# ScalarE in place of GpSimd for the second-layer copies, the residual summed in PSUM, and a reordered routing stage

### What does this kernel compute?

```
def first_block(...):
        ...
        h = rms_norm(x, norm2_g[l]) * (1.0 + sc2) + sh2
        x = x + g2 * moe_ffn(h, router_w[l], router_b[l], exp_w1[l], exp_b1[l], exp_w2[l], exp_b2[l])
    return rms_norm(x, final_g)

def moe_ffn(h, router_w, router_b, w1, b1, w2, b2):
    ...
    logits = (xt @ router_w + router_b).astype(jnp.float32)
    top_v, top_e = lax.top_k(logits, TOP_K)
    gate = jax.nn.softmax(top_v, axis=-1)
    ...
        hb = xb @ w1[e] + b1[e]
        g, u = hb[:, :D_EXPERT], hb[:, D_EXPERT:]
        g = jnp.minimum(g, SWIGLU_LIMIT)
        u = jnp.clip(u, -SWIGLU_LIMIT, SWIGLU_LIMIT)
        glu = g * jax.nn.sigmoid(g * SWIGLU_ALPHA)
        return ((u + 1.0) * glu) @ w2[e] + b2[e]
    ...
    out = jnp.zeros((N, D), y.dtype).at[row_tok].add(y * row_w[:, None].astype(y.dtype))
```

### Which lines change?

ScalarE copies the second-layer weights, behind its other work of each expert. VectorE takes over the output copies and multiplies by g2 there; a copy of the second half of g2 on partitions 64 to 127 and the output biases times g2 are made before the router's result is used. Banks 0 to 3 start from the residual by products with the identity, so the passes behind the loop go, and squares and norm read the banks. The select matrix of the first expert is made as soon as the places are known; one output-bias product stands in front of the first gather, the others behind it. The copy of a bias row for a later layer moves from VectorE to ScalarE. Filler matmuls (keep_busy) become fewer.

```diff
 
-
-        @block.gpsimd
-        def _(pool):
-
-            with pool.Fori(1, N_EXP - 1) as e:
-                for j in range(KD // 2):
-                    pool.wait_ge(w2_ahead_in[j], e * 16)
-                    pool.nop(nofuse=True)
-                    pool.wait_ge(w2_used, e * KD + (2 * j + 2 - KD))
-                    pool.nop(nofuse=True)
...
+
+            def fill_second_layer(e):
+
+                for j in range(KD // 2):
+                    act.wait_ge(w2_ahead_in[j], e * 16)
+                    act.nop(nofuse=True)
+                    act.wait_ge(w2_used, e * KD + (2 * j + 2 - KD))
+                    act.activation(w2_pair[j], w2_ahead[j], ACT.Copy).then_inc(w2_in[2 * j], 16)
+
+            with act.Fori(0, N_EXP - 2) as e:
+                expert(e)
+                fill_second_layer(e + 1)
+            with act.Fori(N_EXP - 2, N_EXP) as e:
+                expert(e)
...
             load_roots(0)
+            act.wait_ge(spread_done, N_EXP + 1)
             for i in range(NT):
-                act.wait_ge(moe_out_ready, i + 1)
-                ins = act.activation(z[:, i, :], x_res[:, i, :], ACT.Square, accum_out=sumsq[:, i:i + 1])
+                ins = act.activation(z[:, i, :], psum[:, 1024 * i:1024 * i + 1024], ACT.Square, accum_out=sumsq[:, i:i + 1])
...
-            keep_busy(bank[7], 6)
+            def start_sums(i, half):
+
+                pe.matmul(bank[2 * i + half], ident, x_res[:, i, 512 * half:512 * half + 512], start=True, stop=True)
+
+            empty(pe, n_jobs - 3)
+            start_sums(1, 0)
+            empty(pe, n_jobs - 1)
+            start_sums(0, 0)
+            start_sums(0, 1)
+            start_sums(1, 1)
+            keep_busy(bank[7], 2)
...
-            keep_busy(bank[7], 1)
+            pe.wait_ge(h2T_act, 8)
             pe.wait_ge(chosen_ready, 1)
...
 
+            def output_bias(i, half):
+
+                pe.matmul(bank[2 * i + half], gatesT[0:N_EXP, P * i:P * i + P],
+                          exp_b2[0:N_EXP, 512 * half:512 * half + 512], start=False, stop=True, skip_group_check=True)
+
             pe.wait_ge(gatesT_ready, 1)
-            pe.wait_ge(h2T_act, 8)
-            for i in range(NT):
-                for half in range(2):
-                    pe.matmul(bank[2 * i + half], gatesT[0:N_EXP, P * i:P * i + P],
-                              exp_b2[0:N_EXP, 512 * half:512 * half + 512], start=True, stop=True)
-            pe.wait_ge(route_ready, 1)
+            output_bias(0, 0)
             gather(1)
             slot_info(bank[5], select, info_done)
+            output_bias(0, 1)
             turn_gathered(1)
+            output_bias(1, 0)
+            output_bias(1, 1)
+            pe.wait_ge(route_ready, 1)
...
 
             pe.wait_ge(xgT_ready, N_EXP + 1)
-            keep_busy(bank[7], 9)
-            pe.wait_ge(moe_out_ready, 2)
+            keep_busy(bank[7], TAIL_FILL)
...
                 dve.tensor_copy(id_gate[:, i, 0:N_EXP, 0], ca("token_id")[:, i:i + 1].to_broadcast([P, N_EXP]))
+            dve.wait_ge(router_in, 48)
+            own.add(dve.tensor_tensor(exp_b2[0:N_EXP, :], exp_b2[0:N_EXP, :], g2b[0:N_EXP, :], ALU.mult))
+            dve.tensor_copy(g2b[64:128, 0:512], g2b[64:128, 512:1024])
             dve.wait_ge(logits_done, 1)
 
-            dve.tensor_copy(bias_row[0:8, :], bank[1][0:8, 0:384]).then_inc(bias_row_ready, 1)
...
             chained(dve.tensor_scalar(over_few, counts[:, 0:N_EXP], float(FEW), float(FEW), ALU.is_gt, ALU.mult))
-            dve.tensor_tensor(slot_two[:, :, 0:N_EXP], slot_of[:, :, 0:N_EXP],
-                              over_few.rearrange("p (o e) -> p o e", o=1).to_broadcast([P, NT, N_EXP]), ALU.subtract)
+            chained(dve.tensor_tensor(slot_two[:, :, 0:N_EXP], slot_of[:, :, 0:N_EXP],
+                                      over_few.rearrange("p (o e) -> p o e", o=1).to_broadcast([P, NT, N_EXP]), ALU.subtract))
+            make_select(0, select_ready)
...
+            def further_output(n):
+
+                dve.wait_ge(ov["y"], n)
+                dve.tensor_tensor(y_ov, bank[4], g2b[:, 0:512], ALU.mult).then_inc(ov["y_copied"], 1)
+
+            def main_output(e):
+
+                dve.wait_ge(w2_used, e * KD + KD)
+                dve.tensor_tensor(y_sb, bank[6], g2b[:, 0:512], ALU.mult).then_inc(y_ready, 1)
+
...
-
-            dve.wait_ge(spread_done, N_EXP + 1)
-
-            for i in range(NT):
-                for half in range(2):
-                    part = slice(512 * half, 512 * half + 512)
-                    product = (gate_part, up_part)[half]
-                    ins = dve.tensor_tensor(product, bank[2 * i + half], g2b[:, part], ALU.mult)
-                chained(ins)
-                for half in range(2):
-                    part = slice(512 * half, 512 * half + 512)
-                    ins = dve.tensor_tensor(x_res[:, i, part], x_res[:, i, part], (gate_part, up_part)[half], ALU.add)
-                ins.then_inc(moe_out_ready, 1)
-                dve.wait_ge(moe_out_ready, i + 1)
+                    main_output(e)
 
...
-                    dve.tensor_scalar(z[:, i, part], x_res[:, i, part], rstd[:, i:i + 1], None,
+                    dve.tensor_scalar(z[:, i, part], bank[2 * i + half], rstd[:, i:i + 1], None,
                                       ALU.mult).then_inc(z_normed, 1)
```

More of the change, by code:

```diff
@@ L39 @@
 SLOTS = 64
+TAIL_FILL = 4
 MORE = (256 - SLOTS) // FEW
@@ L693, in program @@
         more_steps = {n: sem("dve_more_" + n) for n in ("clipped", "up_times_gate", "slot_data")}
-        moe_out_ready = sem("moe_out_ready")
         stored = sem("stored")
-        bias_vectors_in, bias_row_ready = sem("bias_vectors_in"), sem("bias_row_ready")
+        bias_vectors_in, bias_row_done, bias_row_ready = (
+            sem("bias_vectors_in"), sem("bias_row_product"), sem("bias_row_ready"))
         bias_stored, bias_in_b, consts_b_in, final_in = (
@@ L920, in _ @@
                 load_panel(q)
-            sp.wait_ge(moe_out_ready, 2)
+            sp.wait_ge(spread_done, N_EXP + 1)
             sp.wait_ge(bias_stored, 32)
@@ L950, in _ @@
             sp.wait_ge(stored, 32)
-        @block.gpsimd
-        def _(pool):
-            with pool.Fori(1, N_EXP - 1) as e:
-                for j in range(KD // 2):
-                    pool.wait_ge(w2_ahead_in[j], e * 16)
-                    pool.nop(nofuse=True)
-                    pool.wait_ge(w2_used, e * KD + (2 * j + 2 - KD))
-                    pool.nop(nofuse=True)
-                    pool.tensor_copy(w2_pair[j], w2_ahead[j]).then_inc(w2_in[2 * j], 16)
         @block.scalar
@@ L1182, in _ @@
                 for k in (2 * q, 2 * q + 1):
-                    act.activation(h2T[:, k, :], bank[2 + q][:, T * (k % 2):T * (k % 2) + T], ACT.Identity,
+                    act.activation(h2T[:, k, :], bank[4 + q][:, T * (k % 2):T * (k % 2) + T], ACT.Identity,
                                    scale=scale2[:, k:k + 1], bias=mod[:, 24 + k:25 + k]).then_inc(h2T_act, 1)
+            act.wait_ge(bias_row_done, 1)
+            act.activation(bias_row[0:8, :], bank[4][0:8, 0:384], ACT.Copy).then_inc(bias_row_ready, 1)
             act.wait_ge(top_ready, 1)
@@ L1193, in _ @@
                     act.wait_ge(x2_turned, 4 + 2 * i + half + 1)
-                    act.activation(h2[:, i, 512 * half:512 * half + 512], bank[2 + 2 * i + half],
+                    act.activation(h2[:, i, 512 * half:512 * half + 512], bank[(4, 5, 7, 6)[2 * i + half]],
                                    ACT.Copy).then_inc(h2T_act, 1)
@@ L1226, in further_turn @@
                                scale=0.5).then_inc(ov["copied"], 1)
-            def further_output(n):
-                act.wait_ge(ov["y"], n)
-                act.activation(y_ov, bank[4], ACT.Copy).then_inc(ov["y_copied"], 1)
             def main_turn(e):
                 gate_and_turn(gate_ready, tanh_ready, hidden_turned, hiddenT_ready, bank[6], e + 1, lambda: copy_gathered(e + 2))
-            def main_output(e):
-                act.wait_ge(w2_used, e * KD + KD)
-                act.activation(y_sb, bank[6], ACT.Copy).then_inc(y_ready, 1)
             def further_pass(n):
@@ L1245, in further_pass @@
                 further_turn(n)
-                further_output(n)
                 act.wait_ge(ov["done"], n)
@@ L1250, in _, with expert @@
             copy_gathered(1)
-            with act.Fori(0, N_EXP) as e:
+            act.wait_ge(route_ready, 1)
+            def expert(e):
                 count = act.value_load(counts_int_i[0:1, bass.ds(e, 1)], min_val=0, max_val=T)
@@ L1262, in _ @@
                     main_turn(e)
-                    further_output(after)
-                    main_output(e)
                     act.wait_ge(ov["done"], after)
@@ L1744, in _ @@
                     for i in range(NT):
-                        ins = pe.transpose(bank[2 + q][:, T * kk + P * i:T * kk + P * i + P],
+                        ins = pe.transpose(bank[4 + q][:, T * kk + P * i:T * kk + P * i + P],
```

(30 more changed lines are left out.)

### What did one profiled run look like?

How to read it: one execution, slowest core, us unless ns; L and a number is a source line. 1 busy time by engine, 2 the same in 40 slices (tenths; PEclk the granted TensorE clock), 3 DMA queues, 4 the chain that set the end, 5 groups by cost and what they waited for, 6 DMA issues and landing times.

```text
span 2163.6 us, 29263 instructions
## 1 busy us (share of the span) xinstructions
PE 1933.4 (89%) x10886; PEld 1107.7 (51%) x10887; DVE 833.4 (39%) x1547; ACT 452.9 (21%) x875; POOL 222.8 (10%) x124
## 2 busy tenths in 40 slices
PE   6999998987899878867777898999999999999997
PEld 3767767521233212211212222476499976648996
DVE  2223233333232331343233413224367744436776
ACT  1322231100011000000000101112345431024543
POOL 0000000012213222222222212000000000000000
PEclk9999998988999999998999999999999999999999
DMA  9244582699999999999999999933276645433652
GB/s 358 100 156 178 206 243 80 249 385 424 424 410 367 425 424 426 426 426 425 425 425 426 426 378 427 382 117 107 49 209 180 190 128 129 136 107 103 189 174 88
DMA packets 189167, 590.98 MB, mean 273 GB/s; under 512 B 10579, under 2 KB 110738, under 8 KB 153140
## 3 DMA queue, kind: packets, MB, share of 16 engines
q1 hardware_dynamic: 187084, 587.69, 71.6%
q10 hardware_dynamic: 2024, 2.46, 0.4%
HBM read 589.05 MB, written 2.63 MB: 273 GB/s over the span
## 4 chain that ended last, share of the span: by engine, by line
PE 66%; DMA 27%; DVE 3%; ACT 1%; issue 1%; SPq 0%; ACTq 0%; DVEq 0%
DMA lower<-in_exp_w 26%; PE psum L2078 12%; PE psum L1458 8%; PE psum L2090 5%; PE psum L1818 5%; PE psum L1568 5%; PE psum L1573 5%; PE psum L1827 4%; PE psum L1600 3%; PE psum L1540 2%; PE psum L1862 2%; PE psum L1546 1%; PE psum L1466 1%; PE psum L1901 1%; DMA lower<-in_mod_w 1%
## 5 line engine op out<-in xcount | busy, mean ns | idle before, releaser
L962 POOL COPY upper<-upper 128x2048 f32<-128x2048 f32 x120 | 222.6, 1896 | 1113.3 <-PE psum L1881 780.2
L1827 PE MATMUL psum<-lower,upper 128*32 128x512 f32 x1280 | 191.7, 722 | 107.1 <-DMA lower<-in_exp_w 100.7
L2078 PEld LDWEIGHTS psum<-rounded 128*128 128x128 f32 x2112 | 257.4, 188 | 3.6
L2078 PE MATMUL psum<-rounded 128*128 128x256 f32 x2112 | 258.8, 282 | 0.0
L1818 PE MATMUL psum<-lower,upper 128*64 128x512 f32 x896 | 207.3, 608 | 34.3 <-DMA lower<-in_exp_w 34.3
L2544 DVE TENSOR_SCALAR upper<-psum 128x512 f32<-128x512 f32 (+1 forms) x34 | 23.0, 678 | 521.7 <-PE psum L1827 321.4
L1458 PE MATMUL psum<-upper,lower 128*128 128x256 f32 (+1 forms) x880 | 165.6, 388 | 4.1 <-ACT upper L1008 4.1
L1827 PEld LDWEIGHTS psum<-lower,upper 128*32 128x32 f32 x1280 | 37.2, 121 | 254.6 <-issue 134.6
L1818 PEld LDWEIGHTS psum<-lower,upper 128*64 128x64 f32 x896 | 60.5, 137 | 178.5 <-issue 119.6
L1458 PEld LDWEIGHTS psum<-upper,lower 128*128 128x128 f32 (+1 forms) x880 | 130.2, 173 | 35.5 <-issue 10.8
L2531 DVE TENSOR_SCALAR upper<-lower,upper 128x32 f32<-128x32 f32 x132 | 136.6, 1104 | 0.0
(11 more groups left out here) (393 smaller groups left out, 2022.8 us busy)
## 6 DMA issues: line engine op xcount, KB each, us to landing
lower<-in_exp_w SPq DMA_DIRECT2D x128, 2048.0 KB, 24.8
upper<-in_exp_w SPq DMA_DIRECT2D x128, 1024.0 KB, 19.9
lower<-in_ffn_w_up SPq DMA_DIRECT2D x88, 512.0 KB, 5.3
lower<-in_mod_w SPq DMA_DIRECT2D x12, 2048.0 KB, 10.3
lower<-in_w_in SPq DMA_DIRECT2D x12, 2048.0 KB, 9.5
lower<-in_ffn_w_down SPq DMA_DIRECT2D x44, 512.0 KB, 5.7
lower<-in_odd_w_in SPq DMA_DIRECT2D x8, 2048.0 KB, 11.2
lower<-in_even_w_in SPq DMA_DIRECT2D x7, 2048.0 KB, 12.4
```

Of the source, the lines that this page charges most:

```text
L962: pool.tensor_copy(w2_pair[j], w2_ahead[j]).then_inc(w2_in[2 * j], 16)
L1827: ins = pe.matmul(o[32 * r:32 * r + 32].rearrange("p (g n) -> p g n", g=2), rows[:, 0:FEW], gate_and_up(k, r), start=first, stop=last, til ...
L2078: ins = pe.matmul(bank[4 + b][:, T * g:T * g + T], w[:, g, k, :], x[:, k, :], start=(k == m == 0), stop=(k == KD - 1 and m == 2))
```

### How long did it take before?

| | us |
|---|---|
| median of three runs | 2168.78 |
| the profiled execution's own time | 2165.81 |
| its span | 2163.6 |
| TensorE matmul busy | 1933.4 (89%) |
| VectorE busy | 833.4 (39%) |
| ScalarE busy | 452.9 (21%) |
| GpSimd busy | 222.8 (10%) |
| chain that ended last: TensorE, DMA | 66%, 27% |
| weights loaded over the whole span | 273 GB/s |

### What did the forecast say?

The prediction took the transfer of expert weights to bound most of the expert stage; gains of 2 (routing), 6 (two over-full experts) and 4 us (tail) sum to 12 us, giving 2157 us, range 2150 to 2164.

### Faster or slower?

Slower: a run takes 0.83% more time than it did.

The changed kernel takes 2185.74 us (median of four runs, 2183.73 to 2188.67) against 2169.23 us before: 1.0083 times as long, 95% interval 1.0062 to 1.0105. It is slower by about 17 us; 2157 us was predicted, 2150 to 2164.

A forecast was written before the change was run, and what follows sets the result against it.

The forecast's parts named there:

- 3 us of gain: At each of two experts exceeding 64 tokens: GpSimd's delay goes, ScalarE's fills feed the queue later; 3 us net each, 6 in all.
- The prediction's own way to be slower: Expert stage: fills in order on ScalarE delay second-layer loads, 0.5 us for each of 30, 15 us, about 2172 us; slower 0.04.
- The gain expected from removing GpSimd: Over-full experts: three VectorE selects take 5.62 us beside GpSimd's copies, against 0.67 us for four elsewhere; without GpSimd this delay goes.
- The routing: Before the first gather: 5.17 us of output-bias matmuls, all but one product moved into TensorE's waits, select matrix earlier; about 2 us gain.
- The tail and the steady experts: Tail: 5.2 us of VectorE passes leave, one 1.06 us square more exposed, about 4 us net; queue-bound experts: no gain.
- the 12 us: Whole kernel: summed gain of 2 us routing, 6 us at the two over-full experts and 4 us tail.

### Why was the prediction wrong?

**The main cause.** The prediction saw that the fills (the copies of second-layer weights from the buffer ahead into the working buffer), in order on ScalarE, would start only when an expert of more than 64 tokens was finished, and priced that so low that 3 us of gain remained at each of the two. That step failed. The program order on ScalarE puts the fills behind its wait for the extra pass; the next load into the buffer ahead waits for a fill, and all later loads stand in the same queue behind that one. At the first such expert ScalarE sat idle for 14.0 us in front of its fills, the queue's longest wait for a fill grew from 10.3 to 21.2 us, and the queue was empty for 13.9 us against 5.1 us before. The queue sets the pace there, and what it stands idle is not won back: over the stretch around this expert it was busy for 0.96 of 157.1 us before and 0.89 of 169.5 us after, which leaves about 6 and 19 us empty, about as much more as the stretch is longer. The two stretches around these experts became 12.4 and 9.3 us longer in the profile. Moving the four fills ahead of that wait, with nothing else altered, took the kernel from 1.0083 to 1.0016 times the time before (2174.15 us), some 14 us, and the two stretches to 5.1 and 2.9 us above the kernel before. The move of the fills alone, put into the kernel before, cost a factor of 1.0064, about 14 us; the changed kernel with the fills on GpSimd again took 1.0015 times the time before (2173.98 us).

**Where the estimate went astray.** The prediction named the later feeding of the queue but left only some 2.6 us for it (5.6 us won back on VectorE, 3 us net), a size that no row bore out. Once the fills start they feed the queue well (four loads issued within 5.72 us); what was not read is how long it stands before: it ran dry at about 660 us and got its next load at 672.34 us. The kernel before had no slack there either: its own queue had gaps (0.50 of the time busy in one 5 us stretch) although GpSimd filled chunk by chunk beside the output sums. The prediction's own way to be slower, a delay of 0.5 us in each of 30 experts, did not occur either: 17 steady experts took 504.6 us before and 504.9 us after, and the loss lay in two rare ones.

**The gain expected from removing GpSimd.** The prediction took 5.62 us for three of VectorE's selects, beside GpSimd's copies, as time to be won back. The selects did become short (four in 0.68 us), but GpSimd's removal was not needed for that: with GpSimd copying again in the changed kernel they took 0.68 us as well, since by then they stand behind the output copy and start when GpSimd is done (615.33 against 614.63 us). The Trainium skill, in "SBUF — State Buffer", section "Who interferes with whom", says that where a VectorE instruction uses the port pair that these two engines share, the one that issues first has it for its whole instruction and the other stands still. The trace of the kernel before agrees: three selects beside GpSimd's copies took 5.62 us, 1.87 us each, where one copy takes 1.90 us. VectorE now multiplies the output by g2 first (614.98 us), then runs through 2.34 us of its own branch code, and only then makes the selects, so TensorE waits 3.82 us for them where it had waited 2.50 us. With the fills ahead of the wait and the output copies on ScalarE this wait was gone, and TensorE waited 1.86 us for ScalarE instead, which had four fills of 1.9 us in front of a copy; the kernel took 2176.19 us. In both forms an engine's program order ate what was to be won back.

**The routing.** Predicted were 2 us of gain; the profiled run of the changed kernel lost 7.9 us there, because TensorE's granted clock fell to half, 1.2 of 2.4 GHz, and stayed there to 452 us; in the kernel before it also fell (0.59 from 424 to 428 us, 0.50 from 436 to 440) but came back each time. The granted clock is the figure behind the POOL column. In the kernel before:

```profile
420.00:424.00 4.00, 4.00 (x35) 3.92 (x35) 0.53 (x5) 0.39 (x1) 0.00 (x0) 0.98 1.01 426
...
428.00:432.00 4.00, 1.98 (x14) 1.24 (x12) 2.06 (x8) 0.23 (x1) 0.00 (x0) 1.00 0.45 141
...
444.00:448.00 4.00, 4.00 (x43) 0.98 (x40) 0.58 (x4) 0.00 (x0) 0.00 (x0) 1.00 0.53 201
448.00:452.00 4.00, 4.00 (x39) 1.07 (x33) 0.35 (x1) 0.00 (x0) 0.00 (x0) 1.00 0.85 290
```

and in the changed kernel:

```profile
420.00:424.00 4.00, 4.00 (x20) 3.87 (x19) 0.37 (x1) 0.00 (x0) 0.00 (x0) 0.50 1.01 426
...
428.00:432.00 4.00, 2.59 (x13) 2.29 (x12) 1.43 (x6) 0.60 (x1) 0.00 (x0) 0.50 0.98 403
...
444.00:448.00 4.00, 4.00 (x14) 0.45 (x17) 0.25 (x2) 0.00 (x0) 0.00 (x0) 0.50 0.29 109
448.00:452.00 4.00, 4.00 (x24) 0.75 (x20) 0.00 (x0) 0.00 (x0) 0.00 (x0) 0.50 0.00 0
```

The same products, the first expert's hidden sums, took 8.2 us at full clock before (443.38 to 451.59) and 12.1 us here (445.62 to 457.76), the first of them at half clock; the other 4 us were lost ahead of them, where the clock was at 0.50 too. That the order of the work itself was a gain shows in the run with the fills on GpSimd again, whose routing code is the same: there the clock fell too (0.59 from 424 to 428 us) but was at 0.93 from 428 to 432 us, and the first hidden sums began 29.2 us behind the residual's last addition, against 31.5 us before and 35.5 us in the changed kernel; that gain of 2.3 us is about the one predicted, and the sums behind it, which began at half clock again and took 11.3 us, gave it back. What tips the clock was not found: four more filler products ahead of the router left the stretch at 76.8 us, one more in the wait before the counts made it 73.2 us. The same routing instructions took 69.9 us with the fills on GpSimd, 75.4 us with them moved forward on ScalarE and 77.0 us in the changed kernel; with one trace of each it stays open how much of that is chance and how much the rest of the program.

**The tail and the steady experts.** Here the prediction held. The passes of VectorE behind the loop are gone, ScalarE's squares of 1.02 us start at the end of the sums (1414.39 us), and the stretch fell from 14.6 to 10.9 us: 3.6 us of gain, 4 predicted. The 17 steady experts took 504.6 and 504.9 us; ScalarE's fills cost nothing there, where the queue is full.

**The balance.** With the fills moved forward nothing was left of the 12 us. In that run's profile the tail's 3.6 us stand against a routing that lost 6.4 us (75.4 against 69.1 us) and two over-full experts that still lost 5.1 and 2.9 us. By the trace, 3.8 us of the first are TensorE's: it waited 3.82 us for the selects instead of 2.50, and two groups of products behind them, begun at a granted clock of 0.50, took 7.09 us in place of 4.61; no run separates this further. All other stretches came out 7.6 us shorter in this profile, taken of the fastest of its ten runs. The total, 1.0016 with an interval of 0.9999 to 1.0033, can't be told from the kernel before.

### What carries over to other kernels?

When work moves from an idle engine to a busier one, its duration is the smaller question (1897 against 1896 ns here); ask what stands in front of it in the new engine's program, in the rarest branch too, and who waits for it. A copy that frees the buffer of a saturated load queue belongs at the first place where its inputs are ready, ahead of any wait for other work. For an estimate, read from the trace when the queue runs dry and when the moved work would start, and subtract; two rare experts out of 32 decided this change.

### What was not expected of the hardware?

TensorE's granted clock in the routing stage differed between kernels with the same instructions there: from 428 to 432 us it was 0.93 with the fills on GpSimd and 0.50 with them on ScalarE, in the changed kernel and with the fills moved forward alike; and in the changed kernel it stayed at 0.50 although TensorE was busy for 4.00 of 4.00 us in every stretch from 436 to 452 us. Of this the Trainium skill says, in "TensorE: Matmul & The Clock Gate", section "What's actually happening", that the number of matmuls run at the low clock varies from run to run of one kernel; no run here shows it, as each kernel left one trace.
